# Reordering the splits of weight halves and one slab load in the mixer of a two-block network

**Profile.** How to read it: one execution, slowest core, us unless ns; L and a number is a source line. 1 busy time by engine, 2 the same in 40 slices (tenths; PEclk the granted TensorE clock), 3 DMA queues, 4 the chain that set the end, 5 groups by cost and what they waited for, 6 DMA issues and landing times.

```text
span 1397.8 us, 23312 instructions
## 1 busy us (share of the span) xinstructions
PE 1215.1 (87%) x10175; PEld 969.3 (69%) x10175; DVE 609.8 (44%) x899; ACT 443.6 (32%) x588; POOL 0.2 (0%) x4
## 2 busy tenths in 40 slices
PE   5999999999877665766666899999999998999998
PEld 4677689997444333433343699879999898799997
DVE  4445335456121010210111466585555757655555
ACT  5452344335001000000000345543433346443332
POOL 0000000000000000000000000000000000000000
PEclk9999999999998887988998999999999999999999
DMA  9657647389999999999999863435546244454520
GB/s 344 243 188 235 218 154 288 115 324 393 411 410 427 429 429 428 426 428 429 429 427 428 342 241 121 153 131 199 192 169 218 100 152 171 159 192 171 217 85 30
DMA packets 88974, 372.03 MB, mean 266 GB/s; under 512 B 6474, under 2 KB 8312, under 8 KB 76348
## 3 DMA queue, kind: packets, MB, share of 16 engines
q1 hardware_dynamic: 87336, 369.73, 67.7%
q10 hardware_dynamic: 1556, 1.08, 0.3%
HBM read 369.74 MB, written 1.05 MB: 265 GB/s over the span
## 4 chain that ended last, share of the span: by engine, by line
PE 70%; DMA 22%; ACT 3%; DVE 3%; issue 2%; SPq 1%; ACTq 0%; DVEq 0%
DMA arena<-in_moe_w 19%; PE ring L2355 7%; PE ring L1901 6%; PE ring L1900 6%; PE ring L1899 6%; PE acc L2000 5%; PE acc L2001 5%; PE acc L2002 5%; PE acc L1899 1%; PE ring L2046 1%; PE acc L1901 1%; PE acc L1900 1%; PE ring L2048 1%; PE ring L2047 1%; PE ring L2372 1%
## 5 line engine op out<-in xcount | busy, mean ns | idle before, releaser
L2355 PE MATMUL ring<-arena 128*32 128x256 f32 x2048 | 150.5, 459 | 79.5 <-DMA arena<-in_moe_w 72.9
L2355 PEld LDWEIGHTS ring<-arena 128*32 128x32 f32 x2048 | 78.2, 131 | 147.5 <-issue 77.3
L1225 DVE TENSOR_TENSOR wlo<-arena,whi 128x2048 fp32r<-128x2048 f32 x56 | 128.0, 2288 | 73.1 <-ACT whi L814 73.1
L814 ACT ACTIVATE whi<-arena 128x2048 fp32r<-128x2048 f32 x56 | 106.9, 1912 | 92.0 <-PE acc L2002 62.5
L1597 DVE TENSOR_TENSOR arena<-arena,ring 128x128 f32<-128x128 f32 x32 | 12.2, 380 | 260.6 <-ACT arena L1039 260.6
L1039 ACT ACTIVATE arena<-ring 128x128 f32<-128x128 f32 x32 | 8.9, 277 | 351.0 <-PE ring L2355 351.0
L1901 PE MATMUL ring<-xhi,wlo 128*128 128x256 f32 x320 | 90.6, 283 | 0.0
L1900 PE MATMUL ring<-xlo,whi 128*128 128x256 f32 x320 | 90.6, 283 | 0.0
L1899 PE MATMUL ring<-xhi,whi 128*128 128x256 f32 x320 | 90.5, 283 | 0.0
L2372 PE MATMUL ring<-arena 128*32 128x256 f32 x1024 | 61.9, 382 | 29.7 <-DVE arena L1600 26.4
L2372 PEld LDWEIGHTS ring<-arena 128*32 128x32 f32 x1024 | 31.5, 109 | 58.2 <-DVE arena L1600 31.9
(11 more groups left out here) (399 smaller groups left out, 2837.6 us busy)
## 6 DMA issues: line engine op xcount, KB each, us to landing
arena<-in_moe_w SPq DMA_DIRECT2D x95, 2048.0 KB, 21.3
arena<-in_mlp_w_in SPq DMA_DIRECT2D x16, 2048.0 KB, 8.9
arena<-in_mlp_w_out SPq DMA_DIRECT2D x16, 2048.0 KB, 7.8
arena<-in_w_mod SPq DMA_DIRECT2D x11, 2048.0 KB, 8.3
arena<-in_w_in SPq DMA_DIRECT2D x11, 2048.0 KB, 9.8
arena<-in_moba_w_qkv SPq DMA_DIRECT2D x6, 2048.0 KB, 18.4
arena<-in_dil_w_qkv SPq DMA_DIRECT2D x4, 2048.0 KB, 9.2
arena<-in_w_gla_br SPq DMA_DIRECT2D x2, 2048.0 KB, 8.9
```

The lines of the kernel that those rows point to most:

```text
L814: act.activation(hi, raw, ACT.Copy).then_inc(G["whi_ready"], 1)
L1225: dve.tensor_tensor(lo, raw, hi.bitcast(F32), ALU.subtract).then_inc(G["split_ready"], 1)
L2355: ins = pe.matmul(o, xs[:, kt, j, :], w[kt][g], start=(kt == 0), stop=(kt == KT - 1))
```

**Starting point.**

| | before |
|---|---|
| median of 3 runs | 1399.07 us (1398.52 to 1399.60) |
| profiled execution, its own time | 1399.6 us |
| its span | 1397.8 us |
| PE busy | 1215.1 us (87%) |
| DVE busy | 609.8 us (44%) |
| ACT busy | 443.6 us (32%) |
| DMA | 372.03 MB, mean 266 GB/s |

**Reference program.**

```python
def first_block(...):
    sh1, sc1, g1, sh2, sc2, g2 = _adaln(c, w_mod)          # 12 slabs of w_mod, 512 columns each
    hc = _rmsnorm(ctx, norm1_g) * (1 + csc1) + csh1        # "c" in the kernel
    hx = _rmsnorm(x, norm1_g) * (1 + sc1) + sh1            # "x", "h" in the kernel
    ux, qx, kx, vx, lfx, lbx, gx, gtx = _project(hx, ...)  # hx @ w_in, 11 slabs of 512 columns
    pooled_x = _centred_pool_minus_self(ux)
    ox = _gla_bidirectional(qx, kx, vx, lfx, lbx, st_f, st_b)
    x = x + g1 * _mixer_out(pooled_x, ox, gx, gtx, ...)
    x = x + g2 * _hier_moe(...)

def _project(h, w_in, a2_f, ab_f, a2_b, ab_b):             # la_f: log-decays
    la_f = log_sigmoid(lr_f @ a2_f + ab_f) / 16

def _mixer_out(pooled, o, g, gates, ...):
    y_pool = (einsum(pooled, pool_w) * pool_scale) @ w_pool_br     # "y1", "ypool"
    y_gla = (_rmsnorm(o, gla_onorm_g) * silu(g)) @ w_gla_br        # "oT", "ygla"
    return (sigmoid(gate_pool) * y_pool + sigmoid(gate_gla) * y_gla) @ w_o   # "z"
```

**Change tried.** Six orders change; no arithmetic does.

- Slab order: w_in 5 is loaded ahead of modulation slabs 9 and 10, and slab 9 goes to slot 2 instead of slot 1.
- The first half of `hhi` is copied by ScalarE (`x_hi(0)`, ahead of `c_affine(0)`) instead of VectorE, VectorE makes the first `pre_lo` ahead of `x_lo(0)`, and TensorE takes its three passes of `keys_x(0)` in the order high, low weights, low tokens.
- `pre_hi(3)` comes after the two Ln, and `pre_lo(3)` after the four subtractions that make L.
- Around g: `split_hi(5)` comes before the last Silu; `split_lo(2)` comes after y1 instead of before it; `split_lo(5)` comes before the four reads of oT instead of after them, and each of these waits for all of g.
- Around ygla: `split_lo(14 + i)` comes before the product with the gate instead of after it, and `z_low` lags by one turn.

```diff
--- before.py
+++ after.py
@@ -118,13 +118,13 @@
 MIXER_SLOT = {("mod", 0): 2, ("mod", 2): 1, ("mod", 1): 6, ("mod", 3): 2, ("w_in", 2): 0, ("w_in", 3): 1, ("w_in", 1): 0,
               ("w_in", 4): 1, ("w_in", 0): 0, ("w_in", 5): 1, ("w_in", 6): 2, ("w_in", 7): 3, ("w_in", 8): 0, ("w_in", 9): 1,
               ("w_in", 10): 2, ("pool_br", 0): 3, ("gla_br", 0): 0, ("gla_br", 1): 1, ("w_o", 0): 2, ("w_o", 1): 3}
-MIXER_SLOT.update({("mod", s): 1 if s == 9 else 2 for s in range(4, 12)})
+MIXER_SLOT.update({("mod", s): 2 for s in range(4, 12)})
 
 
 def slab_plan():
 
     order = [("mod", 0), ("mod", 2), ("w_in", 2), ("mod", 1), ("mod", 3), ("w_in", 3), ("mod", 4), ("mod", 5), ("w_in", 1), ("mod", 6), ("w_in", 4), ("mod", 7), ("w_in", 0)]
-    order += [("mod", 8), ("mod", 9), ("mod", 10), ("w_in", 5), ("mod", 11)]
+    order += [("mod", 8), ("w_in", 5), ("mod", 9), ("mod", 10), ("mod", 11)]
     order += [("w_in", s) for s in range(6, 11)]
     order += [("pool_br", 0), ("gla_br", 0), ("gla_br", 1), ("w_o", 0), ("w_o", 1)]
     order += [("moe", s) for s in range(3 * NE)]
@@ -857,6 +857,7 @@
             mod_rows(0)
             mod_rows(2)
             pre_hi(0)
+            x_hi(0)
             c_affine(0)
             c_hi(0)
             pre_hi(1)
@@ -880,7 +881,6 @@
             act.wait_ge(G["abs_ready"], 8)
             for half in range(2):
                 act.activation(ez[half], ez[half], ACT.Exp, scale=-1.0).then_inc(G["exp1_ready"], 1)
-            pre_hi(3)
             for half in range(2):
                 act.wait_ge(G["exp1_ready"], half + 1)
                 act.activation(ez[half], ez[half], ACT.Ln, bias=1.0).then_inc(G["ez_ready"], 1)
@@ -890,6 +890,7 @@
                 dst = (vx, vc)[j // 2]
                 act.activation(dst[:, j % 2, 512 * s:512 * s + 512], take("v", i), ACT.Copy).then_inc(freed["A"], 1)
 
+            pre_hi(3)
             mod_rows(4)
             value_tokens(0)
             value_tokens(1)
@@ -944,11 +945,9 @@
             act.activation(utok[:, 1, :], take("u", 1), ACT.Copy).then_inc(freed["A"], 1)
             for i in range(4):
                 b = take("g", i)
-                if i < 3:
-                    split_hi(i + WB)
+                split_hi(i + WB)
                 ins = act.activation(gT[:, 2 * i:2 * i + 2, :], b.rearrange("p (k t) -> p k t", k=2), ACT.Silu)
                 ins.then_inc(freed["A"], 1)
-            split_hi(3 + WB)
             for i in range(8):
                 b = take("gate", i)
                 split_hi(4 + i + WB)
@@ -1292,10 +1291,8 @@
                     dve.tensor_scalar(x_mod[:, kt, :], xT[:, kt, :], scale1[:, 0, kt:kt + 1], mod[:, kt, 0:1], ALU.mult, ALU.add).then_inc(G["h_ready"], 1)
                 dve.wait_ge(G["h_ready"], 4 * q + 4)
                 if q == 0:
-                    dve.tensor_copy(hhi[:, v, :], x_mod[:, v, :]).then_inc(G["hhi_ready"], 1)
+                    pre_lo(0)
                 x_lo(q)
-                if q == 0:
-                    pre_lo(0)
                 c_lo(q)
                 if q == 0:
                     pre_lo(1)
@@ -1317,13 +1314,13 @@
             for i in range(2):
                 dve.wait_ge(G["kT_done"], i + 1)
                 dve.tensor_copy(kT[:, 2 * i:2 * i + 2, :], kT_bank(i).rearrange("p (h t) -> p h t", h=2)).then_inc(G["kT_ready"], 1)
-            pre_lo(3)
             moved(dve, "z", (1, 3))
             for half in range(2):
                 dve.wait_ge(G["ez_ready"], half + 1)
                 for st in (2 * half, 2 * half + 1):
                     v = L[:, 2 * st:2 * st + 2, :]
                     dve.tensor_tensor(v, v, ez[half][:, 2 * (st % 2):2 * (st % 2) + 2, :], ALU.subtract).then_inc(G["L_ready"], 1)
+            pre_lo(3)
             mod_bc(4)
             dve.wait_ge(G["kT_ready"], 2)
             moved(dve, "cum", 3)
@@ -1415,24 +1412,22 @@
             for i in range(2):
                 ins = dve.tensor_copy(pooled[:, 2 * i:2 * i + 2, :], take("pool", i).rearrange("p (g t) -> p g t", g=2))
                 ins.then_inc(freed["V"], 1)
-            split_lo(WB)
             for i in range(2):
                 b = take("y1", i).rearrange("p (g t) -> p g t", g=2)
                 dve.tensor_scalar(y1[:, 2 * i, :], b[:, 0, :], col("pool_scale", 2 * i), None, ALU.mult)
                 ins = dve.tensor_scalar(y1[:, 2 * i + 1, :], b[:, 1, :], col("pool_scale", 2 * i + 1), None, ALU.mult)
                 ins.then_inc(freed["V"], 1)
-            split_lo(1 + WB)
-            split_lo(2 + WB)
+            for i in range(4):
+                split_lo(i + WB)
 
             for i in range(4):
                 tt, q = divmod(i, 2)
                 b = take("oT", i).rearrange("p (k r t) -> p k r t", k=2, r=2)
-                moved(dve, "g", (1, 3)[q])
+                moved(dve, "g", 3)
                 for r in range(2):
                     v = gT[:, 4 * q:4 * q + 4, tt * P:(tt + 1) * P].rearrange("p (k r) t -> p k r t", r=2)[:, :, r, :]
                     ins = dve.scalar_tensor_tensor(v, b[:, :, r, :], col("gla_onorm_g", r), v, ALU.mult, ALU.mult)
                 ins.then_inc(freed["V"], 1)
-            split_lo(3 + WB)
             for s in range(7, 11):
                 split_lo(4 + 2 * (s - 7) + WB)
                 split_lo(4 + 2 * (s - 7) + 1 + WB)
@@ -1456,14 +1451,16 @@
 
             for i in range(4):
                 b = take("ygla", i).rearrange("p (k t) -> p k t", k=2)
+                split_lo(12 + i + WB)
                 v = gates[:, KT + 2 * i:KT + 2 * i + 2, :]
                 ins = dve.tensor_tensor(v, b, v, ALU.mult)
                 ins.then_inc(freed["V"], 1)
                 moved(dve, "ygla", i)
                 z = sq[:, 2 * i:2 * i + 2, :]
                 dve.tensor_tensor(z, z, v, ALU.add).then_inc(G["z_ready"], 1)
-                split_lo(12 + i + WB)
-                z_low(i)
+                if i:
+                    z_low(i - 1)
+            z_low(3)
             split_lo(16 + WB)
             split_lo(16 + 1 + WB)
 
@@ -2054,8 +2051,8 @@
                 mod_cols(s)
             kept_busy(acc[:, 1, 512:], 8, P)
             pe.wait_ge(G["prehi_ready"], 1)
-            for p_, what in ((0, G["hhi_ready"]), (2, G["hlo_ready"]), (1, G["prelo_ready"])):
-                pe.wait_ge(what, 1)
+            for p_, (what, n) in enumerate(((G["hhi_ready"], 1), (G["prelo_ready"], 1), (G["hlo_ready"], 1))):
+                pe.wait_ge(what, n)
                 for i in range(2):
                     keys_x(0, (p_,), i)
             for s in MODS[2:]:
```

**Estimate beforehand.** The mixer, the first 340 us, was taken as bound almost wholly by TensorE's chain, with the expert weights starting later by the same amount. Terms 3.1 + 3.3 + 1.4 + 0.2 = 8.0 us gave 1407.0 us, range 1402.5 to 1410.0.

**After the run.** Slower: a run takes 0.93% more time than it did.

| | before | after |
|---|---|---|
| median | 1398.80 us (4 executions) | 1412.12 us (1408.62 to 1413.57, 4 executions) |
| ratio to before | | 1.0093 (95% interval 1.0073 to 1.0113) |
| in a later measurement | 1398.28 us (11) | 1415.68 us (1412.33 to 1417.19, 5), ratio 1.0133 (1.0110 to 1.0156) |
| span of the profiled execution | 1397.8 us | 1416.5 us |
| first gather of the experts starts at | 342.89 us | 359.33 us |

The change makes the kernel slower, by 13.3 us in the first measurement and by 17.4 us in the second. The profiled execution after took 1418.3 us itself and lies above all timed ones, so places are read from it, and sizes are checked against the other runs. The mixer, read by the start of the experts' first gather, ends 16.4 us later in it (359.33 - 342.89).

A forecast was written before the change was run, and what follows sets the result against it.

The forecast's parts named there:

- three new waits of TensorE: In the mixer: TensorE waits for weight splits made later, forecast at 3.1, 3.3 and 1.4 us.
- The wait for the low part of weight half 2: At the end of y1: the split comes behind the reads of y1, so TensorE waits 0.8 + 2.3 = 3.1 us.
- The wait of the first gate's product for a bank of oT: After g's last product: VectorE reads oT after half 5's low part, 5.0 us, transposes cover 1.75; gate waits 3.3 us.
- The wait for PRE 3: Around Ln: low part ready near 78.0 us, TensorE wants it at 76.6, so it waits 1.4 us.
- The slab order: In weight loading: leaves w_in 5 early, where nobody waits; within the 0.2 us counted for the small changes.
- the lagged z_low: Around ygla: costs at most tenths; within the 0.2 us counted for the small changes.
- the early move of hhi: Early in the mixer: lies under the load of a modulation slab; within the 0.2 us counted for the small changes.
- its way to a faster kernel: Clock rise near 52 us comes some 12 us sooner, gives 6 us, first two waits hidden: 1395 us; faster 0.06.

**Why the forecast direction held and its size did not.**

The forecast was slower by 8.0 us, from three new waits of TensorE; measured were 13.3 us in the first measurement and 17.4 us in the second. The main cause is as forecast: VectorE makes two weight splits later than TensorE wants them. With the order around g changed alone, the kernel took 1407.93 us against 1397.19, 10.7 us more, and its mixer ended 7.05 us later. Two other terms were missed: a loop around ygla, 2.4 us where 0.2 was counted, and slow products behind the waits, about 5.5 us where nothing was counted. With them the sum would have been 15.7 us, between the two measurements.

- The wait for the low part of weight half 2, moved behind the reads of y1, was put at 3.1 us. TensorE waits 3.3 us, after the reads of y1 and a subtraction of 2.2 us. Right.
- The wait of the first gate's product for a bank of oT, which VectorE now reads after the split of half 5, was put at 3.3 us. It is 1.3 us before the last turn of oT, for the Silu that now stands behind a split, and 2.0 us before the gate: 3.3 us. Right in size, in two pieces instead of one.
- The wait for PRE 3, the weight half whose split moved behind Ln, was put at 1.4 us. It is 1.1 us, with the table load of 1.28 us between Exp and Ln and the four subtractions as taken. Right.
- The slab order, the lagged z_low and the early move of hhi were put at 0.2 us together, and the move of VectorE's splits around ygla, ahead of the product with the gate, was given no term of its own. This step failed. In ScalarE's program order the next split stands behind the high part of z, which waits for VectorE, which now makes the low part of the weights first. Split 1.9, low part 2.3, product and sum 1.3 and high part 0.6 add up to 6.1 us, and the trace has 6.19 from turn to turn, where TensorE's product takes 5.8. Over four turns this ends in a wait of 1.9 us on zlo. With that part changed alone the first gather of the experts is 2.4 us late and the kernel takes 1402.14 us, 4.9 us more. The forecast gave "at most tenths" without following the turns, and so did not ask whether each turn starts from the same place as the one before.
- The slab order was said to harm nobody. Modulation slab 9 now comes behind w_in 5 in the queue and into the slot that slab 8 must leave, and slab 10 into the one that slab 9 must leave: TensorE waits 0.4 us for slab 9 and 1.5 us for slab 10 in the first profile of the changed kernel, 1.3 us together in the second, and not at all before. The early order gave this back, see next.
- The early hhi move was said to lie under a load. It does: TensorE waits 2.6 us for hhi instead of 1.6 us for the high part of the weights, ends that work at 38 us, and the gap of 1.5 us that stood there ahead of the slab is gone. With the gap the low clock behind it went too, in all five profiles of kernels with these orders, and it stayed in the two of kernels with one part of the change but without them: the stretch from 43 us on, which took 9.3 us at a mean granted clock of 0.68, takes 6.5 us at 1.00. The rows before and after:

```profile
43.00:52.30 9.30, 9.30 (x78) 5.54 (x78) 4.14 (x9) 3.97 (x6) 0.00 (x0) 0.68 0.92 340
```

```profile
43.50:50.00 6.50, 6.50 (x78) 3.90 (x77) 4.15 (x9) 3.98 (x6) 0.00 (x0) 1.00 0.88 278
```

  It was a trade: behind the longer wait for hhi a shorter stretch at the lower clock is new, a mean of 0.51 to 0.61 from 31.0 to 34.5 us in the five, but most of it lies under the load of the slab: the next product of the keys starts 0.4 us later than before (43.53 against 43.17). The forecast named an earlier rise of the clock as its way to a faster kernel, with 6 us from a clock that rose near 52 us. Before, the clock stands at 0.50 from 43 us and at 1.00 from 49 us on, so there was less to win: the change gives 2.8 us there, and the whole of slab order, early orders and PRE 3 nets about 0.4 us (the changed kernel with the g part put back against the ygla part alone, 345.70 against 345.31 us at the first gather).
- The forecast took the products behind a wait at full speed. This is the second step that failed. In both profiles of the changed kernel the third product of g takes 7.5 us and the first gate 8.7 us instead of 5.8, and the product with w_o also slows: the mean granted clock in these stretches is 0.77, 0.65 and 0.75 in the first profile. TensorE stood still for 3.3, for 1.3 and 2.0, and for 1.9 us before them. With idle products put into the waits, so that TensorE does not stand still, the same products take 6.0 and 6.1 us at full clock, the mixer ends 5.5 us sooner, and the time on one chip falls from 1415.68 to 1409.23 us. The Trainium skill, page "TensorE: Matmul & The Clock Gate", section "HAM oscillation — how this bites in real kernels", says that a matmul kernel whose tiles wait for data finds the clock throttled at each restart and pays again; the changed kernel's trace agrees, with 5.5 us on top of about 10.8, and the kernels with one part of the change do not, as their waits were followed by the full clock.

What stays open: the drop of the clock is not a fixed price of a wait. With the order around g alone the same waits of 3.3, 1.3 and 2.0 us were followed by products at full clock, and so was the same wait of 1.9 us both with the order around ygla alone and in the changed kernel with the order around g put back, in the one profile of each. So the waits are needed for the drop, which both profiles with filled waits lack, but they are not enough, and what else decides is not shown. The times do not show the 5.5 us each time either: on the first chip the kernel with filled waits took 1412.22 us, 15.0 above before, although its mixer was only 10.8 us late, while on the second it took 10.95 more, just its mixer's lateness. Of the other 4 us on the first chip, about 1.5 arise at the first scores of the second block, where a stretch at a clock near 0.66 stands in three of the five profiles in which the order around g is changed; 2.4 us are the distance of before's profiled execution from its median there. Stages behind the mixer differ between executions of one kernel, too: in the second profile of the changed kernel two stretches ran at full clock that ran at a mean near 0.66 in the profile of before, at 1130 and 1185 us, and its lateness fell from 15.9 to 13.0 us over them.

**What to carry to other kernels.**

When a split, copy or cast is moved behind another engine's step, look at what that engine's program order makes wait next, and walk two turns of the loop instead of one: a loop of 6.2 us against a product of 5.8 looks harmless in a single turn and ends in a wait of 1.9. Work on VectorE or ScalarE that is 44% or 32% busy is not free to move: it has a deadline, here the end of y1, and behind it every microsecond is TensorE's. A new wait of TensorE can cost more than its length, since the products behind it may run at the lower clock: price it with a range, and read the granted clock behind it in the profile.

**What the runs showed of the hardware.**

In both profiles of the changed kernel a wait of 1.9 us in the product with w_o was followed by a stretch of matmuls at 0.43 us instead of 0.23. The same wait in two kernels with only a part of the change was followed by matmuls at 0.23 us, so a wait of one length may or may not cost the clock. Where an idle gap of 1.5 us early in the kernel was closed, the full clock stood at 43 us instead of from 49 us on. That the gap is the cause is argued from its place; the early orders were not tried one by one.
